# A trunk of four mixers and a cross-attention on eight cores: memory weight tiles split whole, two buffers moved, the order of all stages drawn anew

## What was changed

Each of the 16 memory tiles is rounded by one ScalarE instruction and subtracted by one VectorE instruction, on 128x1024; `part_of` gives the slice and `part_no` counts the parts. TensorE waits for the whole tile. `qT` and `oT` leave the memory beside the weight slots, which four rows of padding now fill, so that the query needs no value tile done; the first value product waits for four value tiles and the second for the other four. All of MERGE is new, with 34 split steps and not 50.

```diff
 TILE_KINDS = TILE_ORDER
 
 MERGE = (
-    'w p5 w a p8 a p2 a p2 a p11 a p a p5 a p8 a2 p2 a p2 w p2 a s a3 p2 s p3 a p3 w p s p2 a w a s p3 a p9 a p a p '
-    'a s a s a s w p a2 w p a p4 a p2 s p a2 p w a p a p2 a2 p a p a2 p a p a5 p a p a p a p a2 p a2 p3 a p11 a p2 '
-    'a p2 a2 p a p a w a p a p a p a2 p a2 w p4 b p3 b p16 b p5 b p b p7 b t p5 t p2 b p b2 p3 b p10 w t b p3 c w '
-    'b2 t p b c t2 c b c b t b p t c p b p2 w p b3 p b p2 b2 c p b2 p b2 p b p b p w p b p b2 c p b2 p2 b p b2 p c '
-    'p5 b p3 b p3 w b p b p2 b w p3 b p2 b2 p2 b p5 w p3 w b p7 b p6 b p4 g b p3 g p3 g p2 g b p3 b p g w g b p3 b '
-    'p b2 p b p g b g p2 b p h p6 b p2 g p g2 p m g p g p4 m p g p5 c p m p c p2 c2 p c2 p c p c5 p c2 h p9 w c p c '
-    'p2 c p2 c w c4 p2 w p c w c p2 c p7 h p2 w h2 w p c p2 h2 c w p3 h p4 w h c w p c p2 h p2 h c w p2 w c2 p4 w p '
-    'c p w c p8 w c2 p w p2 c p6 h c p3 w p c p2 w p h w h c p w h p c p w p h p c2 h c w c p w c2 w p h c2 p3 w p '
-    'c2 p2 w p w h c p c2 p2 w p c p2 w c b w p w2 p c2 p h p6 z10 ')
+    'w p2 a p4 w p9 a2 p8 a p4 a2 p6 a p3 a p5 a p4 a p w p2 a p s a w a2 p s p3 a w p4 s p2 a2 s p4 a p7 a p2 s a '
+    'p a2 s a s a2 p2 a w p4 a p3 a p a3 p2 a p a2 p a p a p a p a s a4 p a p a2 p2 a2 p a p a p w p14 a p2 a2 w p2 '
+    'a p2 a2 p a p w a p a p a p a w a p a2 p b p10 w p2 b p4 b p6 b p3 b p6 t p3 b p4 c t b p4 b2 p3 b p w p7 t b '
+    'p2 b c p b c t b t c t c b2 t b2 p c p b t p b p b p c b p c p b2 p c b p b p c2 p b2 c p b p c b p2 c b2 p2 '
+    'b2 w p b p w b p4 c p2 b p c w b c2 b p b c p3 c b p c b c p b c p b p3 c p w p c p b c b p2 b p c2 p2 b c2 p2 '
+    'c p2 c p3 c p3 c p2 b p4 b p c2 b c p b g p3 g p2 b p g b g p b p3 w p3 b c g p c g p2 b w p2 b g b w g p3 c '
+    'p4 c p b p5 g2 p3 g m p b g p3 c p2 g p9 m p4 h p c p h p4 w p3 m p11 h w h p9 h w p2 h p6 c p h w p7 h p h w '
+    'h p c p4 w p3 c p3 c p w p5 c p5 h p w p3 h c p3 c p c h p w h2 c g p w p2 c2 p c h w c p c2 p h c2 p3 c2 p w '
+    'p2 h p w b c p h p2 w p2 c h p3 w c p c p6 z10 ')
 
 
 def sb_units():
@@ -227,7 +227,7 @@
         needs = [proj(*both[b - 2])] if b >= 2 else []
         if t in mem_tiles():
             needs.append(proj(*raw_of[raw_of.index(t) - LOOSE_SLOTS]))
-        for q in range(2 if b else 0):
+        for q in range(0 if b == 0 else 1 if t in mem_tiles() else 2):
             step(high, ("wsp", b, q), *needs)
 
     def cut(chain, *firsts):
@@ -241,11 +241,11 @@
     step(end, ("mix", 1))
     step(end, ("hT",))
     step(end, ("x2n",))
-    step(end, ("query", 0), proj("mv", 4))
-    step(end, ("score", 0), *[proj("mk", j) for j in range(KT)])
+    step(end, ("query", 0))
+    step(end, ("score", 0), proj("mv", 3), *[proj("mk", j) for j in range(KT)])
     for stage in (("query", 1), ("pT", 0), ("score", 1)):
         step(end, stage)
-    step(end, ("value", 0), *[proj("mv", j) for j in range(KT)])
+    step(end, ("value", 0), *[proj("mv", j) for j in range(KT // 2)])
     return {"a": first, "b": second, "g": past, "h": hgrn, "c": conv, "s": s0, "t": s1, "m": mem, "w": high, "z": end}
 
 
@@ -373,8 +373,7 @@
             loose = st.enter_context(nc.sbuf_tensor("loose", [P, LOOSE_SLOTS, KT, P], F32))
             wraw = st.enter_context(nc.sbuf_tensor("wraw", [P, 2, 4, P], F32))
         _whi_wlo = sb("whi_wlo", [P, 4, D])
-        qT, oT = (sb(n, [P, KT, P]) for n in ("qT", "oT"))
-        _last_tiles = sb("last_tiles", [P, 2, T])
+        _last_tiles = sb("last_tiles", [P, 4, T])
         probs = sb("probs", [P, D])
         probsT = sb("probsT", [P, KT, P])
 
@@ -388,7 +387,7 @@
         mem_lo = sb("mem_lo", [P, KT, M], F32R)
         gain_f, junk = sb("gain_f", [P, D]), sb("junk", [P, D])
         mem_hi = sb("mem_hi", [P, KT, M], F32R)
-        _under = sb("under", [P, 2, T])
+        qT, oT = (sb(n, [P, KT, P]) for n in ("qT", "oT"))
         wq_sb = sb("wq_sb", [P, KT, D])
 
         banks = [ctx.enter_context(nc.psum_tensor(f"bank{i}", [P, HALF], F32)) for i in range(3)]
@@ -482,7 +481,8 @@
 
         def part_no(kind, q):
 
-            return 2 * whole_list.index(kind) - 1 + q
+            b, n = whole_list.index(kind), len(split_kinds)
+            return 2 * b - 1 + q if b < n else n + b - 1
 
         shift_list = [t for t in FIRST + tuple(tiles) if t[0] == "xw" or (t[0] == "rw" and t[2] in "rkv")]
         shift_no = {t: n for n, t in enumerate(shift_list)}
@@ -608,10 +608,14 @@
         def two_heads(buf, w):
             return buf.rearrange("p (e s) -> p e s", e=2)[:, :, 0:w]
 
+        def part_of(kind, q):
+
+            return slice(None), slot_of(whole_list.index(kind)), slice(4 * q, 4 * q + 4) if kind in split_kinds else slice(0, KT)
+
         def raw_half(kind, q):
             if kind in split_kinds:
                 return wraw[:, q]
-            return loose[:, loose_kinds.index(kind) % LOOSE_SLOTS, 4 * q:4 * q + 4]
+            return loose[:, loose_kinds.index(kind) % LOOSE_SLOTS]
 
         def tile_done(eng, kind):
 
@@ -871,8 +875,7 @@
                 wh, wl = (w[:, at].rearrange("p k n -> p (k n)") for w in (whi, wlo))
                 if k == 0:
                     pe.wait_ge(sem("m_lo"), 1)
-                if k % (4 if kind[0] == "mk" else 2) == 0:
-                    pe.wait_ge(sem("w_low"), part_no(kind, int(k > 0)))
+                    pe.wait_ge(sem("w_low"), part_no(kind, 0))
                 if kind[0] == "mk":
                     key = kind + (0,)
                     if k == 0:
@@ -1343,12 +1346,12 @@
 
             def value(n):
                 if n == 0:
-                    for q in range(KT // 2):
-                        pj.wait_read(pe, ("mv", q, "m0"))
-                        tn.wait_read(pe, ("mv", q, "m1"))
                     values_of(n)
 
             def values_of(n):
+                for q in range(2 * n, 2 * n + 2):
+                    pj.wait_read(pe, ("mv", q, "m0"))
+                    tn.wait_read(pe, ("mv", q, "m1"))
                 tn.wait_read(pe, ("pT", n))
                 bank = value_ring(n).pe_open(pe, ("value", n))
                 for j in range(4):
@@ -1467,7 +1470,7 @@
                     e = loose_kinds.index(kind)
                     act.wait_ge(sem(f"loose_loaded{e % LOOSE_SLOTS}"), 16 * (e // LOOSE_SLOTS + 1))
                 tile_done(act, whole_list[b - 2] if b >= 2 else FIRST[2])
-                done(act, nc.scalar.copy(whi[:, slot_of(b), 4 * q:4 * q + 4], raw_half(kind, q)), "w_high")
+                done(act, nc.scalar.copy(whi[part_of(kind, q)], raw_half(kind, q)), "w_high")
 
             def copy_out(ring, key, dst, scale=None, func=None, bias=None):
                 bank = ring.rd_open(act, key)
@@ -1786,7 +1789,7 @@
                 tt(mem_lo[:, :, :], mem_raw, mem_hi[:, :, :].bitcast(F32), SUB, "m_lo")
 
             def wsp(b, q):
-                kind, part = whole_list[b], (slice(None), slot_of(b), slice(4 * q, 4 * q + 4))
+                kind, part = whole_list[b], part_of(whole_list[b], q)
                 dve.wait_ge(sem("w_high"), part_no(kind, q))
                 tt(wlo[part], raw_half(kind, q), whi[part].bitcast(F32), SUB, "w_low")
 

```

## The program it belongs to

```python
def reference(x, mem, ...):            # x (1, 1024, 1024), mem (1, 256, 1024), one layer
    h = rms_norm(x, norm_mix[l])
    p = h @ w_in[l]                    # 1024 -> 3904 columns, four groups
    p_a, p_b, p_c, p_d = jnp.split(p, splits, axis=-1)
    y_a = rwkv7_mixer(...)             # delta-rule recurrence, 4 heads of 64
    y_b = conformer_conv_mixer(...)    # GLU, causal depthwise conv of width 31, LayerNorm, swish
    y_c = hgrn2_mixer(...)             # gated linear recurrence
    y_d = stick_breaking_mixer(...)    # causal attention without softmax
    y = jnp.concatenate([y_a, y_b, y_c, y_d], axis=-1).astype(x.dtype)
    x = x + y @ w_out[l]
    hx = rms_norm(x, norm_xattn[l])
    mn = rms_norm(mem, norm_mem[l])
    # q = hx @ wq, k = mn @ wk, v = mn @ wv; softmax(q k^T / 16) v @ wo, 4 heads of 256
    x = x + memory_cross_attention(hx, mn, xattn_wq[l], xattn_wk[l], xattn_wv[l], xattn_wo[l])
    return rms_norm(x, norm_final)
```

## The kernel as it stood

| what | before |
|---|---|
| time, median of 3 | 488.16 us |
| profiled execution | 486.9 us, span of its slowest core 484.9 us |
| spans of the 8 cores | 471.7 to 484.9 us, clock 0.960 to 0.987 |
| TensorE, VectorE, ScalarE busy | 88%, 57%, 39% |
| chain that ended last from 300 us on, `cacc` taps and `wlo` on VectorE | 6.1% and 4.9% of the span |
| ScalarE, `whi` of 128x512 from `loose` | 620 ns, 32 times |
| ScalarE, ACTIVATE `A<-A` of 128x1024 | 1060 ns |
| products of one key tile | 24, started every 0.12 us (362.78, 362.90, 363.02 us) |

### Profiler output for the unedited kernel

One profiled execution on the slowest core, in us unless ns is written; L12 is line 12 of the kernel. 1 busy time (PEld: TensorE's weight loads), 2 busy tenths in 40 slices (PEclk: granted clock), 3 DMA queues, 4 the chain that ended last, 5 costly groups with the idle time before them and its releaser, 6 DMA issues.

```text
span 484.9 us, 11624 instructions; the slowest of 8 cores (471.7 to 484.9 us)
## 1 busy us (share of the span) xinstructions
PE 425.1 (88%) x4936; PEld 339.0 (70%) x4936; DVE 275.6 (57%) x477; ACT 188.5 (39%) x288; POOL 29.3 (6%) x27
## 2 busy tenths in 40 slices
PE   3999899899988999986886999997686999969894
PEld 3878579777775667776665777766585989539751
DVE  3987887556343436676433354645999988410202
ACT  4642463743310045585120222456834437120302
POOL 4963000000000000000000000000000000000000
PEclk9999999899999999998999899999979999999887
DMA  8715620012500003002006013102594951398001
GB/s 224 257 48 151 170 79 23 7 39 57 144 4 3 1 24 108 1 24 66 24 3 181 19 35 104 40 1 87 160 308 153 283 167 63 101 284 310 0 0 43
DMA packets 13378, 46.01 MB, mean 95 GB/s; under 512 B 1616, under 2 KB 2832, under 8 KB 11664
## 3 DMA queue, kind: packets, MB, share of 16 engines
q1 hardware_dynamic: 13184, 44.23, 30.2%
q10 hardware_dynamic: 144, 1.05, 0.7%
HBM read 44.75 MB, written 0.52 MB: 93 GB/s over the span
## 4 chain that ended last, share of the span: by engine, by line
PE 70%; DVE 12%; ACT 7%; issue 5%; DMA 4%; SPq 1%; DVEq 0%; POOL 0%; ACTq 0%
PE bank L918 10%; PE bank L919 8%; PE bank L920 8%; PE units L953 7%; PE bank L934 5%; PE bank L1371 4%; ACT B L1401 3%; DMA wq_sb<-in_wq 3%; PE bank L1313 3%; PE bank L832 3%; PE duo L832 2%; PE units L832 2%; DVE wlo L1716 2%; DVE cacc L1719 2%; PE bank L953 2%
## 5 line engine op out<-in xcount | busy, mean ns | idle before, releaser
L918 PE MATMUL bank<-act_hi,whi 128*128 128x512 f32 x160 | 72.4, 453 | 0.0
L919 PE MATMUL bank<-act_lo,whi 128*128 128x512 f32 x160 | 64.0, 400 | 0.0
L920 PE MATMUL bank<-act_hi,wlo 128*128 128x512 f32 x160 | 63.9, 399 | 0.0
L953 PE MATMUL units<-A 64*64 64x64 f32 x1696 | 46.1, 226 | 15.8 <-issue 8.2
L953 PEld LDWEIGHTS units<-A 64*64 64x64 f32 x1696 | 39.8, 138 | 26.4 <-issue 22.6
L934 PE MATMUL bank<-h_own,loose 128*128 128x128 f32 (+1 forms) x288 | 43.9, 293 | 1.5 <-issue 1.5
L934 PEld LDWEIGHTS bank<-h_own,loose 128*128 128x128 f32 x288 | 38.4, 194 | 3.8 <-issue 1.9
L918 PEld LDWEIGHTS bank<-act_hi,whi 128*128 128x128 f32 x160 | 30.5, 190 | 11.3 <-issue 4.0
L920 PEld LDWEIGHTS bank<-act_hi,wlo 128*128 128x128 f32 x160 | 30.5, 191 | 7.4
L919 PEld LDWEIGHTS bank<-act_lo,whi 128*128 128x128 f32 x160 | 30.7, 192 | 5.1 <-issue 1.0
L1399 ACT ACT_TABLE_LOAD x20 | 25.7, 1283 | 18.8 <-PE bank L934 7.9
(11 more groups left out here) (308 smaller groups left out, 810.9 us busy)
## 6 DMA issues: line engine op xcount, KB each, us to landing
loose<-in_w_tiles SPq DMA_DIRECT2D x34, 512.0 KB, 5.8
wraw<-in_w_tiles SPq DMA_DIRECT2D x20, 256.0 KB, 3.3
A<-in_x_turned SPq DMA_DIRECT2D x8, 512.0 KB, 9.6
w_out_sb<-in_w_out SPq DMA_DIRECT2D x4, 1024.0 KB, 9.6
wq_sb<-in_wq SPq DMA_DIRECT2D x4, 1024.0 KB, 11.4
wo_sb<-in_wo SPq DMA_DIRECT2D x4, 1024.0 KB, 21.0
loose<-in_w_first SPq DMA_DIRECT2D x8, 192.0 KB, 9.7
A<-in_mem_turned ACTq DMA_DIRECT2D x1, 1024.0 KB, 6.3
```

The lines of the kernel that those rows point to most:

```text
L918: mm(bank, wh, act_hi[:, k, cols], start=k == 0, stop=False)
L919: mm(bank, wh, act_lo[:, k, cols], start=False, stop=False)
L920: ins = mm(bank, wl, act_hi[:, k, cols], start=False, stop=k == KT - 1)
L953: ins = mm(bank[w][to, j * CH:(j + 1) * CH], a(r, 2 * j + x), b(r, 2 * j + x), start=n == 0, stop=n == len(terms) - 1)
```

## On the chip

The kernel now needs 4.3% less time.

The changed kernel takes 466.38 us, the median of 4 runs (465.66 to 468.14), against 487.55 us of the kernel before beside it (4 runs, 485.49 to 489.54): a ratio of 0.957, 95% interval [0.952, 0.962]. That is 4.3% faster; forecast were 484 us with 477 to 491 as the range.

The account below looks back on a forecast made before the run. The prediction took TensorE (88% busy) to bound the kernel, but VectorE between 337 and 424 us. 6 us of idle time regained, less about 1.5 and 0.5 us, gave 4 us off 488.2: 484 us, range 477 to 491.

Parts of the forecast that it names:

- VectorE, not TensorE, limits the end of the projections, and 32 taps leave that stretch.: Between 337 and 424 us VectorE is busy 74 of 87; 32 taps, 11 us of its work, move ahead.
- A whole subtraction takes about 1224 ns and a whole rounding about 1060, 2.6 and 2.9 us saved, half a microsecond lost on later first halves.: On 16 memory tiles one instruction replaces two: VectorE saves 2.6 us, ScalarE 2.9; later first use costs 0.5 us.
- Of 11 us idle on the page's core, 6 go.: Between 337 and 424 us TensorE idles 11 us on the profiled core; 6 of these were expected to go.
- The taps cost the recurrence 1.5 us in the stretch ahead.: In the stretch before 337 us, taps moved there delay steps of the recurrence, about 1.5 us lost.
- The way to the other side, 494 us: With two slots, taps queued ahead of whole subtractions stall TensorE 1 us on ten tiles; recurrence loses 2 us more.
- The buffers of the query and the relaxed value wait change little.: New query buffers and relaxed value-tile wait change little, as ten end steps follow the last piece in both orders.

## Looking back

### Why the prediction had the direction and missed the size

The change made the kernel 4.3% faster, 487.55 to 466.38 us, where 484 us were forecast. The main cause is the new order of the stages, not the whole splits: the old kernel with nothing but the new order took 465.9 us (beside 485.04), and the changed kernel in the old order 486.74 us (beside the same 485.04). Within the order it is first the joint placing of convolution taps, weight splits and HGRN levels around the stretch of the memory keys, from the first key product to the first value product (the key stretch), where VectorE was full: in the median of the cores it went from 34.8 to 27.0 us. Ahead of it, from the first split-tile product to the last, another 5.0 us went, 282.3 to 277.3. With the convolution's steps put back to their old places the changed kernel took 487.52 us, no gain at all, though a part of that loss (one wait of 5.5 us) was made by that mixture itself; with the convolution alone moved the old kernel took 480.73 us, a ratio of 0.994.

- *VectorE, not TensorE, limits the end of the projections, and 32 taps leave that stretch.* Right, but only a part. From the first key product to the first value product VectorE worked 31.84 of 34.70 us before and 21.94 of 27.00 after (core 6), and TensorE's idle time there fell from 5.5 to 0.5 us. The chain that ended last went from 12% on VectorE to 6%. With the convolution alone moved, though, VectorE was busy for only 25.2 of 32.1 us, and the stretch still took 31.9 us in the median: TensorE now waited for the small HGRN levels, 3.2 us on core 6. The shares that the forecast gave this path, 6.1% in taps and 4.9% in low halves, are shares of the chain's 185 us from 300 us on and not of the span: 11.3 and 9.1 us, or 2.3% and 1.9% of the span.
- *A whole subtraction takes about 1224 ns and a whole rounding about 1060, 2.6 and 2.9 us saved, half a microsecond lost on later first halves.* The durations were right (1225 and 1049 ns), and that they would weigh little too: everything but the order came out at 1.003 [1.000, 1.007], so even the net saving was not there. The Trainium skill, VectorE: DVE Perf Modes, section "The TRN2 errata", gives a full-precision tensor_tensor add (N + 151) / 0.96 ns; as an estimate that is 1224 ns for 1024 elements and 691 for 512, and the trace agrees with 1225 and 692: halving the number of instructions saves one fixed part each.
- *Of 11 us idle on the page's core, 6 go.* This is the step that failed first, by size. From the last split-tile product to the output projection the median core lost 10 us (83.7 to 73.7): 2.2 up to the first key product, 7.8 from there to the first value product, nothing behind it. Nearly all of the miss of this term is in what it started from: the 11 us were read on a core that was granted 0.86 of its clock from the first key product to the first value product, and its slowed products, 31.2 us busy of 35.5, filled waits for VectorE. Core 0 had its full clock there and took 34.7 us with 27.15 busy. From the last split-tile product to the output projection it was idle for 15.5 us before and 6.1 after, so 9.4 us of 15.5 went, a share of 0.61 where the forecast had 0.55. Nor did the moved taps bring it alone, as the forecast had it: with the convolution alone in the new order the median core won 4.6 us of the 10 (79.1 us left). The rest needs three placings together. The stretch from the first key product to the first value product was 31.9 us with the convolution alone, 32.8 with convolution and splits, 33.4 with convolution and HGRN's own-block steps, 36.1 with the splits alone, and 27.1 with convolution, HGRN, memory norm and splits. Which of HGRN's own-block steps, its earlier chain and the memory norm completes the set was not separated.
- *The taps cost the recurrence 1.5 us in the stretch ahead.* Not so. From the first split-tile product to the last the changed kernel took 277.3 us in the median of the cores, not 282.3 (fastest core 274.4, not 277.9). With the convolution's steps back in their old places and all else changed it took 277.0, so the taps cost 0.3 us there; moved alone in the old kernel they made it 283.3, 1.0 us more, where the cores lie between 278.6 and 288.6. Most of the 5 us gained comes with the splits, which gave 278.3 us moved alone, and the sum had no term for them. Recurrence and attention moved alone gave 284.2. They pay only in company: with all but these two in the new order it was 286.1 us, with all of it 277.2. The taps and splits are not what they make up for, as these two alone gave 276.8; the HGRN chains or the memory norm are, and which was not separated. The forecast read the new order only where it counted taps.
- *The way to the other side, 494 us, with a stall of 1 us on each of ten whole subtractions.* It did not come in the changed order, where TensorE was idle for 0.5 us in all from the first key product to the first value product. It did come, with other numbers, when the convolution's steps alone were put back: TensorE then waited 5.8 us for low halves of value tiles, and the kernel took 487.52 us. Its parts also come to more than was said, 488.2 + 10 + 2 less a third of 11, that is 496.5 us.
- *The buffers of the query and the relaxed value wait change little.* Right: 465.9 us without them, 466.38 with them.
- *Not in the sum at all: the differences between the cores.* The metric is the slowest core. Before the change it took 484.9 us and the fastest 471.7, after it 462.8 and 457.2. Of the 22.1 us between the slowest cores of before and after, 11.8 lie between the first and the last split-tile product (289.1 and 277.3 us), 8.5 between the first key product and the first value product (35.5 and 27.0). A second core of before, just as slow, lost its time at the end: 52.5 us from the first query product on, where every core of after took 44.7 to 44.9. Median span of the cores: 478.3 to 460.5 us, so 17.8 us of the gain are common: 10.0 where the forecast had 6, 5.0 ahead of it where it had a loss of 1.5, 1.6 behind the first query product, and small rests. The forecast priced one core's idle time and let the clock stand.

The clock, core by core (span and mean granted TensorE clock), before:

```profile
core 4: 484.9 us, clock 0.960
...
core 6: 471.7 us, clock 0.984
```

and after:

```profile
core 6: 462.8 us, clock 0.991
core 7: 460.9 us, clock 0.976
```

Work out the span times what was not granted: 0.040 x 484.9 = 19.4 us on core 4, 0.016 x 471.7 = 7.5 us on core 6. The difference, 11.9 us, is most of the 13.2 us between those two cores of one kernel. After the change it is 0.009 x 462.8 = 4.2 us on the slowest core. But core 7, with 0.024 x 460.9 = 11.1 us not granted, was no slower, so what is not granted is a bound of the loss and not the loss. What the core did before its clock fell shows in two windows of core 4 before the change:

```profile
340.00:344.00 4.00, 0.88 (x8) 0.88 (x9) 1.76 (x2) 3.84 (x6) 0.00 (x0) 0.99 0.01 2
344.00:348.00 4.00, 4.00 (x43) 3.71 (x41) 3.77 (x3) 3.54 (x6) 0.00 (x0) 0.58 0.08 12
```

TensorE stood for 3.1 of 4 us, and in the next 4 us it was granted 0.58 of its clock, that is mostly 1.2 and not 2.4 GHz, though it had work all the time. The Trainium skill, TensorE: Matmul & The Clock Gate, section "HAM oscillation — how this bites in real kernels", says that waits between bursts of matmuls bring the clock down to half rate, at a cost of half of the time spent there. These rows agree on the fall. On the cost the cores of before do not agree everywhere: from the first key product to the first value product five of them were granted 0.86 to 0.90 and took 34.7 to 35.5 us, and the three that were granted 1.00 took 34.7 to 34.8, since VectorE set the pace there. That the new order's shorter waits are what raised the clock is argued from such rows and from its mean on all cores, higher in both kernels with the whole new order; it was not isolated.

### What to carry to other kernels

Where each engine runs its part of one fixed order, don't price a new order step by step: look for the stretch where a second engine is full (here VectorE at 92% of the key stretch), ask whether all of the chains that meet there were re-placed together, and count that nearly all idle time of the bounding engine may go. Read that idle time on a core that had its full clock in the stretch: a lowered clock hides it (7.6 us at 1.00, 4.3 at 0.86 in the same stretch of one kernel). Try one chain alone only to learn, not to judge: moved alone, the splits gained nothing significant (0.997, interval 0.992 to 1.001) and the convolution 0.6%, and without the convolution the rest won nothing, in part for a wait of that mixture's own. On eight cores add what the spread between cores can give back, and read the granted clock of the slowest and of the fastest core before setting the range.

### What the runs showed that was not expected

- TensorE's busy time is not a floor: in the key stretch it fell from 29.18 to 26.51 us with the same products, as the clock went from 0.90 to 1.00. Nor is a higher clock a gain by itself: before the change that stretch took 34.7 us at 0.90 with 29.18 us busy and 34.7 us at 1.00 with 27.15 us busy.
- After the change that stretch has two limits close together: TensorE was busy for 26.51 of its 27.00 us, and the DMA engines for 0.99 of it at 316 GB/s, where they had 0.73 and 245 GB/s before. Which would hold a further gain back was not tested.
- The cores of one kernel with the same instructions differed by 13.2 us before and by 5.6 us after the change; the part from the first query product to the end alone took between 44.7 and 52.5 us on the cores of before. Core 0 was granted 0.80 of its clock near the end, core 2 0.93 (the same window):

```profile
460.00:480.00 20.00, 15.34 (x45) 7.68 (x43) 3.51 (x5) 3.54 (x9) 0.00 (x0) 0.80 0.04 16
```

```profile
460.00:480.00 20.00, 13.74 (x47) 6.93 (x45) 3.51 (x5) 3.55 (x9) 0.00 (x0) 0.93 0.07 26
```
